# Up projection of a two-layer hybrid trunk: 512-column products of the high weights, low products apart, halves summed into SBUF

## The chip, the core and the metric

The kernel runs on one core of one Trainium2 chip. The metric is the device time of one execution in microseconds; each kernel is run several times and the median is taken. One execution is also recorded by the hardware profiler, and the rows below come from it.

Engines are named as in the profile: PE is TensorE's matmul, PEld its weight load, DVE is VectorE, ACT is ScalarE, POOL is GpSimd, SP is the queue that issues most transfers.

## What is computed

Two layers (DEPTH = 2) on 256 tokens of width 1024. Each layer has a mixing part with four groups of attention heads, and then the part that the change touches, a gated MLP with a causal depthwise convolution of width 3 over the tokens:

```python
h = rms_norm(x, ffn_norm[i])
u = causal_depthwise_conv(h @ w_up[i], conv_w[i], conv_b[i])     # w_up: 1024 x 5632
x = x + (jax.nn.silu(u[..., :D_FF]) * u[..., D_FF:]) @ w_down[i] # D_FF = 2816
x = x + (p[i] @ ple_proj[i]) * jax.nn.sigmoid(x @ ple_gate[i])
```

Inputs and output are f32.

## The kernel before

Everything stays in SBUF between stages; only weights stream in. To keep f32 accuracy with the faster product type fp32r, each operand is split into a high part (rounded to fp32r) and a low part (the rest), and a product is the sum of three: high x high, high x low, low x high. `split_product` (lines 897 to 902) issues these three matmuls into one PSUM region. For the MLP the activations stand transposed as `hT_h` and `hT_l`, 8 blocks of 128 rows by 256 tokens, and the weights are the stationary operand.

Weights come in units of 128x2048 f32. SP loads a unit into `raw` (six slots, line 348) once TensorE has released the unit six before it. ScalarE makes the high part `wh` (three slots, function `high`, line 567), when the unit has landed and TensorE has released the unit three before it. GpSimd makes the low part, `wl = raw - wh` (six slots, function `low`, line 438). TensorE waits for the low part and signals `w_used` with the last matmul of a unit.

The hidden width is cut into 11 steps of 256 gate and 256 value columns. A step has three units: two of `w_up` (the gate half and the value half) and one of `w_down`. TensorE's program runs `up(0)`, `up(1)`, `up(2)`, `down(0)`, and then in a hardware loop `up(s)`, `down(s - 2)` for s from 3 to 10, at the end `down(9)` and `down(10)`. So a down projection comes two steps behind its up projection.

- `up(s)`: for each half and each of two 128-column blocks `j`, eight split products of 256 columns (lines 1309 to 1312; L899, L900 and L901 in the profile): 96 matmuls. Outputs go to PSUM banks 4 and 5 in even steps, and 6 and 7 in odd ones, two blocks to a bank. It waits for `conv_done` of the step before the last.
- ScalarE's `mlp(s)`, in the order of its queue: `high` of the next step's two up units; four times tap 2 of the convolution with the bias (line 834), from PSUM into `cv`, which lies in `pb` or `pt`; silu of the gate half (842); the high part of the gated product, `gT_h` (848); `high` of the next down unit (851).
- VectorE's `mlp(s)`: four times tap 1, then four times tap 0 (line 1813, `scalar_tensor_tensor`: PSUM times a per-row weight plus `cv`, into `cv`), the gated product (1818), and the low part `gT_l` (1820).
- GpSimd runs `low` of the units in order and nothing else in this stage.
- `down(s)`: 24 matmuls of 512 columns into banks 0 to 3, with `gT_h` and `gT_l` stationary.

Each engine runs its own queue in order; semaphores named in `F` connect them. `hT`, the f32 activations of the mixing part, isn't read during the MLP.

Other lines that matter below: L1795 adds a projection to `x` (one PSUM and one SBUF input), L1661 scales latents in the mixing part (`scalar_tensor_tensor`, both tensors in SBUF), L1669 and L1648 are subtractions and additions of SBUF tensors, L494 are GpSimd's products for the rotary tables, L430 GpSimd's power for inverse roots.

## Time and profile before

| | us |
|---|---|
| median of 3 runs | 696.39 (696.35 to 697.73) |
| profiled execution | 696.44 |
| its span, first to last instruction | 694.6 |
| PE busy | 679.6 (98% of the span) |
| DVE, ACT, POOL busy | 347.9, 397.1, 392.5 |

The difference of 1.8 us between the profiled execution and its span lies outside of the recorded instructions. Busy time of PE is modelled: matmuls are pipelined, so single durations overlap, and the pace of a stream is read from start to start. Times within the trace count from the span's start.

### The profile page before, as it was taken

To read this page: it belongs to the slowest core of one execution; us is meant where nothing else is said; L and a number is where in the kernel's file an instruction comes from. 1 tells how busy PE (TensorE), PEld (TensorE's weight loads), DVE (VectorE), ACT (ScalarE), POOL (GpSimd) and SP (SyncE) were. 2 spreads that over 40 slices of the span, in tenths; PEclk is the share of its full clock that TensorE was granted. 3 is DMA by queue.
4 is the path that set the end of the run, shared out by engine and by line. 5 is a ranking of instruction groups with operands and counts; after the bars stand their busy time and mean duration, and the time that the engine had idled before them with its cause. 6 is when DMAs were issued, how large, how long until landed. Compare 5 with 4: busy or idle time off the path is not lost.

```text
span 694.6 us, 11414 instructions
## 1 busy us (share of the span) xinstructions
PE 679.6 (98%) x4452; PEld 614.3 (88%) x4452; DVE 347.9 (50%) x574; ACT 397.1 (57%) x582; POOL 392.5 (57%) x214
## 2 busy tenths in 40 slices
PE   6999999999999999999999999999999999999997
PEld 5988988799999999998879889878999999999985
DVE  5876867745333333335268587666363333333333
ACT  5659774565555555555355787746655555555542
POOL 5523201159888888887810232012798877777781
PEclk9999999999999999999999999999999999999999
DMA  8962131665555555553395322153555555555401
GB/s 292 378 217 61 61 122 63 219 199 182 182 184 183 188 188 190 192 193 113 103 307 199 132 94 78 62 179 125 182 183 184 187 182 193 190 190 193 163 30 61
DMA packets 74564, 115.05 MB, mean 166 GB/s; under 512 B 2464, under 2 KB 58400, under 8 KB 74272
## 3 DMA queue, kind: packets, MB, share of 16 engines
q1 hardware_dynamic: 73248, 111.75, 48.2%
q10 hardware_dynamic: 1280, 2.81, 1.1%
q8 instruction: 24, 0.39, 0.2%
q14 instruction: 12, 0.10, 0.1%
HBM read 113.51 MB, written 1.05 MB: 165 GB/s over the span
## 4 chain that ended last, share of the span: by engine, by line
PE 88%; DVE 5%; ACT 3%; DMA 2%; SPq 1%; issue 1%; POOL 0%; DVEq 0%; ACTq 0%
PE ps L899 24%; PE ps L900 24%; PE ps L901 24%; DMA raw<-w_in 2%; PE ps L988 2%; PE ps L1025 2%; PE ps L913 1%; DVE wl L1512 1%; PE ps L1008 1%; PE ps L979 1%; PE ps L953 1%; PE ps L1018 1%; DVE wl L1781 1%; SPq L297 1%; PE ps L1164 1%
## 5 line engine op out<-in xcount | busy, mean ns | idle before, releaser
L438 POOL TENSOR_TENSOR wl<-raw,wh 128x2048 fp32r<-128x2048 f32 (+1 forms) x72 | 324.5, 4539 | 87.3 <-ACT wh L567 87.3
L567 ACT ACTIVATE wh<-raw 128x2048 fp32r<-128x2048 f32 (+1 forms) x102 | 185.7, 1828 | 113.7 <-PE ps L901 107.2
L899 PE MATMUL ps<-hT_h,wh 128*128 128x256 f32 x752 | 214.0, 285 | 0.9 <-DVE wl L1512 0.8
L900 PE MATMUL ps<-hT_l,wh 128*128 128x256 f32 x752 | 213.0, 283 | 0.0
L901 PE MATMUL ps<-hT_h,wl 128*128 128x256 f32 x752 | 212.9, 283 | 0.0
L899 PEld LDWEIGHTS ps<-hT_h,wh 128*128 128x128 f32 x752 | 144.3, 192 | 2.9 <-DVE wl L1512 1.6
L900 PEld LDWEIGHTS ps<-hT_l,wh 128*128 128x128 f32 x752 | 144.4, 192 | 0.8
L901 PEld LDWEIGHTS ps<-hT_h,wl 128*128 128x128 f32 x752 | 144.4, 192 | 0.0
L1813 DVE SCALAR_TENSOR_TENSOR pb<-ps,conv,pb 128x255 f32<-128x255 f32 (+1 forms) x96 | 39.7, 475 | 109.1 <-ACT pb L834 108.9
L425 POOL TENSOR_SCALAR st<-st 128x2 f32<-128x2 f32 (+3 forms) x26 | 9.3, 359 | 148.7 <-ACT lat L626 74.6
L1813 DVE SCALAR_TENSOR_TENSOR pt<-ps,conv,pt 128x255 f32<-128x255 f32 (+1 forms) x80 | 33.0, 476 | 97.1 <-ACT pt L834 97.0
L899 PE MATMUL ps<-wh,hT_h 128*128 128x512 f32 (+1 forms) x220 | 80.3, 365 | 0.0
L901 PE MATMUL ps<-wh,hT_l 128*128 128x512 f32 (+1 forms) x220 | 79.0, 359 | 0.0
L900 PE MATMUL ps<-wl,hT_h 128*128 128x512 f32 (+1 forms) x220 | 78.9, 359 | 0.0
L899 PE MATMUL ps<-wh,gT_h 128*128 128x512 f32 x192 | 75.3, 392 | 0.0
L900 PE MATMUL ps<-wl,gT_h 128*128 128x512 f32 x192 | 75.0, 391 | 0.0
L901 PE MATMUL ps<-wh,gT_l 128*128 128x512 f32 x192 | 74.8, 390 | 0.0
L1512 DVE TENSOR_TENSOR wl<-raw,wh 128x2048 fp32r<-128x2048 f32 (+1 forms) x30 | 62.0, 2076 | 2.1 <-ACT wh L567 2.1
L901 PEld LDWEIGHTS ps<-wh,hT_l 128*128 128x128 f32 x220 | 41.6, 189 | 6.2
L900 PEld LDWEIGHTS ps<-wl,hT_h 128*128 128x128 f32 x220 | 41.6, 189 | 5.8
L899 PEld LDWEIGHTS ps<-wh,hT_h 128*128 128x128 f32 x220 | 41.6, 189 | 5.8
L901 PEld LDWEIGHTS ps<-wh,gT_l 128*128 128x128 f32 x192 | 36.1, 188 | 7.6
(270 smaller groups left out, 937.1 us busy)
## 6 DMA issues: line engine op xcount, KB each, us to landing
raw<-w_up SPq DMA_DIRECT2D x44, 1024.0 KB, 5.1
raw<-w_down SPq DMA_DIRECT2D x22, 1024.0 KB, 4.9
raw<-w_in SPq DMA_DIRECT2D x16, 1024.0 KB, 9.2
raw<-w_o SPq DMA_DIRECT2D x6, 1024.0 KB, 4.9
raw<-ple_gate SPq DMA_DIRECT2D x6, 1024.0 KB, 4.9
raw<-w_in SPq DMA_DIRECT2D x4, 704.0 KB, 5.8
ng<-norm_gains ACTq DMA_DIRECT2D x2, 1024.0 KB, 6.4
raw<-w_o SPq DMA_DIRECT2D x4, 512.0 KB, 3.4
```

What stands on the lines that cost most here:

```text
L297: eng.dma_start(sg[:], small_gains[layer].partition_broadcast(P)).then_inc(F["sg_landed"], 16)
L425: return pool.tensor_scalar(stat(a, n), stat(a, n), 1.0 / width, EPS, ALU.mult, ALU.add)
L438: pool.tensor_tensor(wl[:, slot, 0:n], raw[:, slot, 0:n], wh[:, u % RING, 0:n].bitcast(F32), ALU.subtract).then_inc(ffn_l_made, 1)
L567: act.activation(wh[:, u % RING, c:n], raw[:, slot, c:n], ACT.Copy).then_inc(h_made, 1)
L899: pe.matmul(dst, a_h, b_h, start=start, stop=False, skip_group_check=True)
L900: pe.matmul(dst, a_h, b_l, start=False, stop=False, skip_group_check=True)
L901: return pe.matmul(dst, a_l, b_h, start=False, stop=stop, skip_group_check=True)
L913: mm = pe.matmul(o, hT[:, k, tok], raw[:, slot, c], start=k == 0, stop=k == KT - 1, skip_group_check=True)
L988: pe.matmul(o, q(h)[:, P:SEQ], k(h)[:, 0:SEQ], start=(i == 0), stop=False, skip_group_check=True)
L1025: mm = pe.matmul(ps[:, bank, 256 + h * HD:256 + (h + 1) * HD], pt[:, c:c + P], v(h, k), start=(k == 0), stop=(k == TT - 1), skip_group_che ...
L1512: tt(wl[:, slot, c:n], raw[:, slot, c:n], wh[:, u % RING, c:n].bitcast(F32), ALU.subtract).then_inc(l_made, 1)
L1813: stt(o, ps[:, bank + half, j * 256:j * 256 + SEQ - d], conv[:, tap, f], o, ALU.mult, ALU.add).then_inc(F[name], 1)
```

## The change

The activations' high and low parts become one tile `hT_hl`, in which the high and the low 256 columns of a block lie side by side. For each half and block `j`, `up` now issues eight matmuls of 512 columns (high weights times both activation parts) and then eight of 256 columns (low weights times the high part). The left 256 columns of a PSUM bank collect high x high and low x high, the right 256 columns high x low. Each block has a bank of its own: banks 4 and 5 for the gate half and 6 and 7 for the value half, in every step.

The two halves of a bank have to be added. ScalarE copies the right halves of two banks into `up_l`, VectorE adds them to the left halves into `up_s` (both lie in `hT`), and the three taps of the convolution read `up_s` in place of PSUM. TensorE waits for `up_summed` of the step before, half by half, in place of `conv_done`. On VectorE the order is now sum, two taps 1, two taps 0 for the gate half, and the same for the value half; on ScalarE copy, two taps 2, copy, two taps 2.

```diff
@@ -137,6 +137,7 @@
     "group_out": 4, "group_sq": 8, "group_done": 4, "sb_z": 3, "sb_abs": 3, "sb_exp": 3,
     "sb_log": 3, "sb_soft": 3, "sp_high": 3, "sp_low": 3, "sb_minus": 3, "sb_probs": 3, "groups_T": 4, "mix_ready": 4, "mix_low": 4,
     "wo_done": 3, "x_mid": 4, "tap2": 4 * STEPS, "tap1": 4 * STEPS, "conv_done": 4 * STEPS,
+    "low_half": 2 * STEPS, "up_summed": 2 * STEPS,
     "silu": STEPS, "prod": STEPS, "g_high": STEPS, "g_low": STEPS, 
     "proj_done": 3, "pp_ready": 4, "down_done": 3, "x_mlp": 4, "gate_ready": 3, "sigmoid": 4, "ple_term": 4,
     "x_done": 4, "tables": 1, "sg_landed": 16, "uq_landed": 16, "uq2_landed": 16,
@@ -189,8 +190,8 @@
         with nc.sbuf_tensor("proj_h", [P, SLOT], F32R) as proj_h:
             pass
         hT = sb("hT", [P, KT, SEQ])
-        hT_h = sb("hT_h", [P, KT, SEQ], F32R)
-        hT_l = sb("hT_l", [P, KT, SEQ], F32R)
+        hT_hl = sb("hT_hl", [P, KT, 2, SEQ], F32R)
+        hT_h, hT_l = hT_hl[:, :, 0], hT_hl[:, :, 1]
         gT_h = sb("gT_h", [P, 2, 2, SEQ], F32R)
         gT_l = sb("gT_l", [P, 2, 2, SEQ], F32R)
         with nc.sbuf_tensor("pT_l", [P, 2, SEQ], F32R) as pT_l:
@@ -253,6 +254,7 @@
 
         mk = hT[:].rearrange("p k n -> p (k n)")[:, 0:TT * H * QK].rearrange(
             "p (t h n) -> p t h n", t=TT, h=H)
+        up_l, up_s = hT[:, 0:4, :], hT[:, 4:8, :]
         mq = lat[:, 0:768].rearrange("p (t h n) -> p t h n", t=TT, h=H)
         mkv = pr[:, 0].rearrange("p t (h n) -> p t h n", h=H)
 
@@ -821,7 +823,6 @@
 
                 def mlp(s, par, this, u, turn=0):
 
-                    bank = 4 + 2 * par
                     high(u, turn)
                     high(u + 1, turn)
 
@@ -829,10 +830,15 @@
                         act.wait_ge(F["g_low"], base["g_low"] + s - 1)
                     for half in range(2):
                         unit_done(act, layer, this + half, turn)
+                        if not (isinstance(s, int) and s < 1):
+                            act.wait_ge(F["up_summed"], base["up_summed"] + (s - 1) * 2 + half + 1)
+                        act.activation(up_l[:, 2 * half:2 * half + 2, :],
+                                       ps[:, 4 + 2 * half:6 + 2 * half, SEQ:512], ACT.Copy
+                                       ).then_inc(F["low_half"], 1)
+                        act.wait_ge(F["up_summed"], base["up_summed"] + s * 2 + half + 1)
                         for j in range(2):
                             f = bass.ds(s * 2 + (half * FT + j), 1)
-                            act.activation(cv[par][:, 2 * half + j, :],
-                                           ps[:, bank + half, j * 256:(j + 1) * 256],
+                            act.activation(cv[par][:, 2 * half + j, :], up_s[:, 2 * half + j, :],
                                            ACT.Identity, bias=conv[:, 3, f],
                                            scale=conv[:, 2, f]).then_inc(F["tap2"], 1)
                     down_early = isinstance(s, int) and s == 1
@@ -1278,16 +1284,14 @@
 
                 x_T(hn, AT_MIDDLE, ("hn_ready", 0), free="pp_ready")
 
-                def up(s, par, u, turn=0, first=False):
+                def up(s, u, turn=0, first=False):
 
                     for half in range(2):
                         slot, high = unit(u + half, turn)
-                        if half == 0:
-
-                            if not (isinstance(s, int) and s < 1):
-                                pe.wait_ge(F["conv_done"], base["conv_done"] + (s - 1) * 4)
+                        if not (isinstance(s, int) and s < 1):
+                            pe.wait_ge(F["up_summed"], base["up_summed"] + (s - 1) * 2 + half + 1)
                         for j in range(2):
-                            o = ps[:, 4 + 2 * par + half, j * 256:(j + 1) * 256]
+                            bank = 4 + 2 * half + j
                             cols = [slice(k * 256 + j * P, k * 256 + (j + 1) * P)
                                     for k in range(KT)]
                             if first and half == 0 and j == 0:
@@ -1296,20 +1300,24 @@
                                 for k, c in enumerate(cols):
                                     if k % 4 == 0:
                                         pe.wait_ge(F["xT_high"], base["xT_high"] + 7 + k // 4)
-                                    pe.matmul(o, wh[:, high, c], hT_h[:, k, :], start=k == 0,
-                                              stop=False, skip_group_check=True)
-                                    pe.matmul(o, wl[:, slot, c], hT_h[:, k, :], start=False,
-                                              stop=False, skip_group_check=True)
+                                    pe.matmul(ps[:, bank, 0:SEQ], wl[:, slot, c], hT_h[:, k, :],
+                                              start=k == 0, stop=False, skip_group_check=True)
                                 for k, c in enumerate(cols):
                                     if k % 4 == 0:
                                         pe.wait_ge(F["xT_low"], base["xT_low"] + 7 + k // 4)
-                                    pe.matmul(o, wh[:, high, c], hT_l[:, k, :], start=False,
-                                              stop=k == KT - 1, skip_group_check=True)
+                                    pe.matmul(ps[:, bank, :], wh[:, high, c],
+                                              hT_hl[:, k].rearrange("p a n -> p (a n)"),
+                                              start=False, stop=k == KT - 1,
+                                              skip_group_check=True)
                                 continue
                             for k, c in enumerate(cols):
-                                mm = split_product(o, wh[:, high, c], wl[:, slot, c],
-                                                   hT_h[:, k, :], hT_l[:, k, :], k == 0,
-                                                   k == KT - 1)
+                                pe.matmul(ps[:, bank, :], wh[:, high, c],
+                                          hT_hl[:, k].rearrange("p a n -> p (a n)"),
+                                          start=k == 0, stop=False, skip_group_check=True)
+                            for k, c in enumerate(cols):
+                                mm = pe.matmul(ps[:, bank, 0:SEQ], wl[:, slot, c], hT_h[:, k, :],
+                                               start=False, stop=k == KT - 1,
+                                               skip_group_check=True)
                         mm.then_inc(w_used, 1)
 
                 def down(s, par, u, first=False, last=False, turn=0):
@@ -1321,14 +1329,14 @@
                     wide(u, 2, 0, gT_h[:, par], gT_l[:, par], first, last,
                          name="down_done" if last else None, turn=turn)
 
-                up(0, 0, unit_gate(0), first=True)
-                up(1, 1, unit_gate(1))
-                up(2, 0, unit_gate(2))
+                up(0, unit_gate(0), first=True)
+                up(1, unit_gate(1))
+                up(2, unit_gate(2))
                 down(0, 0, unit_gate(2) + 2, first=True)
                 with pe.Fori(0, LOOPS) as turn:
                     for j in range(2):
                         s = LOOP_FROM + j
-                        up(turn * 2 + s, s % 2, unit_gate(s), turn)
+                        up(turn * 2 + s, unit_gate(s), turn)
                         down(turn * 2 + (s - 2), s % 2, unit_gate(s) + 2, turn=turn)
 
                 down(STEPS - 2, 1, U_AFTER)
@@ -1801,17 +1809,20 @@
 
 
                 def mlp(s, par):
-                    bank = 4 + 2 * par
-                    for tap, name, before in ((1, "tap1", "tap2"), (0, "conv_done", "tap1")):
-                        d = 2 - tap
-                        for i in range(4):
-                            half, j = divmod(i, 2)
-                            f = bass.ds(s * 2 + (half * FT + j), 1)
-                            o = cv[par][:, i, d:SEQ]
-
-                            dve.wait_ge(F[before], base[before] + s * 4 + (2 * half + 2 if tap else i + 1))
-                            stt(o, ps[:, bank + half, j * 256:j * 256 + SEQ - d],
-                                conv[:, tap, f], o, ALU.mult, ALU.add).then_inc(F[name], 1)
+                    for half in range(2):
+                        pair = slice(2 * half, 2 * half + 2)
+                        dve.wait_ge(F["low_half"], base["low_half"] + s * 2 + half + 1)
+                        tt(up_s[:, pair, :], ps[:, 4 + 2 * half:6 + 2 * half, 0:SEQ],
+                           up_l[:, pair, :], ALU.add).then_inc(F["up_summed"], 1)
+                        dve.wait_ge(F["up_summed"], base["up_summed"] + s * 2 + half + 1)
+                        for tap, name, before in ((1, "tap1", "tap2"), (0, "conv_done", "tap1")):
+                            d = 2 - tap
+                            for i in (2 * half, 2 * half + 1):
+                                f = bass.ds(s * 2 + (half * FT + i - 2 * half), 1)
+                                o = cv[par][:, i, d:SEQ]
+                                dve.wait_ge(F[before], base[before] + s * 4 + i + 1)
+                                stt(o, up_s[:, i, 0:SEQ - d], conv[:, tap, f], o, ALU.mult,
+                                    ALU.add).then_inc(F[name], 1)
                     dve.wait_ge(F["silu"], base["silu"] + s + 1)
                     dve.wait_ge(F["conv_done"], base["conv_done"] + s * 4 + 4)
                     g = cv[par][:, 0:2, :]
```

## Rows read from the trace of the kernel before

**Rows 1.** The page: busy us of each engine, share, instructions.

```profile
PE 679.6 (98%) x4452; PEld 614.3 (88%) x4452; DVE 347.9 (50%) x574; ACT 397.1 (57%) x582; POOL 392.5 (57%) x214
```

**Rows 2.** Stretches: length; busy PE, PEld, DVE, ACT, POOL; clock, DMA, GB/s.

```profile
19.08:137.90 118.82, 116.24 (x744) 102.04 (x743) 87.38 (x137) 80.76 (x161) 28.72 (x39) 1.00 0.46 156
...
172.82:308.66 135.84, 135.84 (x963) 128.19 (x962) 43.74 (x80) 69.79 (x72) 110.44 (x25) 1.00 0.55 186
```

**Rows 3.** Timeline of PE: start, length, engine, line, operation, tiles, shapes, count.

```profile
206.78 0.40 PE L899 MATMUL ps<-wh,gT_h 128*128 128x512 f32 x1
...
212.24 0.28 PE L899 MATMUL ps<-hT_h,wh 128*128 128x256 f32 x1
...
223.75 0.40 PE L899 MATMUL ps<-wh,gT_h 128*128 128x512 f32 x1
```

**Rows 4.** Timeline of POOL, one round and on; bracketed: idle time, releaser.

```profile
200.49 13.81 POOL L438 TENSOR_TENSOR wl<-raw,wh 128x2048 fp32r<-128x2048 f32 x3 [3.18 <-ACT wh L567]
217.48 9.21 POOL L438 TENSOR_TENSOR wl<-raw,wh 128x2048 fp32r<-128x2048 f32 x2 [3.18 <-ACT wh L567]
```

**Rows 5.** Timeline of ACT in the same round.

```profile
208.80 1.91 ACT L834 ACTIVATE pb<-ps,conv 128x256 f32<-128x256 f32 x4
...
214.97 0.63 ACT L848 ACTIVATE gT_h<-pb 128x512 fp32r<-128x512 f32 x1 [1.79 <-DVE pb L1818]
215.51 1.90 ACT L567 ACTIVATE wh<-raw 128x2048 fp32r<-128x2048 f32 x1
```

**Rows 6.** Timeline of DVE in the same round.

```profile
209.96 3.32 DVE L1813 SCALAR_TENSOR_TENSOR pb<-ps,conv,pb 128x255 f32<-128x255 f32 x8 [10.63 <-ACT pb L834]
213.39 1.46 DVE L1818 TENSOR_TENSOR pb<-pb 128x512 f32<-128x512 f32 x1
```

**Rows 7.** Timelines of DVE and POOL, steps 0 and 1 of layer 0.

```profile
153.28 0.69 DVE L1818 TENSOR_TENSOR pb<-pb 128x512 f32<-128x512 f32 x1
...
166.99 4.34 DVE L1820 TENSOR_TENSOR gT_l<-pt,gT_h 128x512 fp32r<-128x512 f32 x1 [0.70 <-ACT gT_h L848]
...
165.68 5.11 POOL L438 TENSOR_TENSOR wl<-raw,wh 128x2048 fp32r<-128x2048 f32 x1
```

**Rows 8.** L1813 (ns min/median/max); timelines of DVE and POOL at 320.

```profile
L1813 DVE SCALAR_TENSOR_TENSOR pb<-ps,conv,pb x96: 467/473/484, 146.9 to 656.1; 128x255 f32<-128x255 f32 x48, 128x254 f32<-128x254 f32 x48
...
321.12 0.69 DVE L1795 TENSOR_TENSOR x<-x,ps 128x512 f32<-128x512 f32 x1 [2.91 <-PE ps L901]
...
319.37 9.19 POOL L438 TENSOR_TENSOR wl<-raw,wh 128x2048 fp32r<-128x2048 f32 x2 [3.19 <-ACT wh L567]
```

**Rows 9.** Groups by line on ACT: count, busy us, mean ns, idle.

```profile
L834 ACT ACTIVATE pb<-ps,conv 128x256 f32<-128x256 f32 x48 | 23.1, 556 | 5.8 <-PE ps L901 5.8
...
L626 ACT ACTIVATE lat<-hn 128x256 f32<-128x256 f32 x16 | 6.5, 408 | 12.1 <-DVE hn L1593 10.1 <-DVE hn L1747 2.0
```

**Rows 10.** Timelines of DVE and POOL, L1661 in layer 0 and in layer 1.

```profile
25.44 0.62 DVE L1661 SCALAR_TENSOR_TENSOR pr<-pr,st,sg 128x192 f32<-128x192 f32 x1
...
23.39 2.46 POOL L494 TENSOR_TENSOR gc<-rope_c,sg 128x128 f32<-128x128 f32 x1
...
366.81 0.41 DVE L1661 SCALAR_TENSOR_TENSOR pr<-pr,st,sg 128x192 f32<-128x192 f32 x1
```

**Rows 11.** Timelines of DVE and POOL, L1669 in both layers.

```profile
27.51 1.02 DVE L1669 TENSOR_TENSOR uq_l<-uq,uq_h 128x768 fp32r<-128x768 f32 x1
28.46 0.95 DVE L1669 TENSOR_TENSOR ukv_l<-ukv,ukv_h 128x512 fp32r<-128x512 f32 x1
...
27.68 1.17 POOL L494 TENSOR_TENSOR gc<-rope_c,sg 128x128 f32<-128x128 f32 x1
...
369.19 0.68 DVE L1669 TENSOR_TENSOR ukv_l<-ukv,ukv_h 128x512 fp32r<-128x512 f32 x1
```

**Rows 12.** Timelines of DVE and POOL at 41.

```profile
41.73 0.42 DVE L1648 TENSOR_TENSOR lat<-tmp 128x256 f32<-128x256 f32 x1
...
41.44 3.02 POOL L430 TENSOR_TENSOR st<-st,neg_half 128x16 f32<-128x16 f32 x1
```

## The prediction

> **What bounds the kernel now.** I read the page first, then stretches, then one round of the loop engine by engine. The page puts PE at 98% of the span, all other engines far below [rows 1]. The stretch view shows where: in the eight loop rounds of layer 0, PE is busy for all 135.84 us, and POOL for 110.44 us, which is 81% [rows 2]. So TensorE sets this stage, and the reader should ask two things: how much the change takes off PE, and how far away POOL is.
>
> PE's round first [rows 3]. A down projection of 24 products of 512 columns runs from 206.78 to 212.24, 5.46 us or 227.5 ns each. The up projection of 96 products of 256 columns runs from 212.24 to 223.75, 11.51 us or 119.9 ns each. A round is 16.97 us.
>
> POOL's round next [rows 4]. Three subtractions that make wl, 13.81 us back to back (starts 4.59 apart, each 4.63 long), then 3.18 us of waiting for ScalarE. That is 16.99 us, the same as PE's. Call the three A, B, C: A is the low part of a down unit, B and C of the two up units. ScalarE makes A's high part at 215.51, after the gT_h copy at 214.97 [rows 5]; that copy waits for the product g at L1818, 213.39 to 214.85 [rows 6]. A's subtraction then ends at 217.48 + 4.63 = 222.11, and PE wants it at 223.75: 1.64 us of slack.
>
> The product is the row to stop at. It takes 1.46 us here but 0.69 us at 153.28, where POOL is idle. In step 1 POOL subtracts without a pause, and the L1820 subtraction, of the same size, takes 4.34 us: it starts at 166.99, POOL's instruction of 165.68 goes to 165.68 + 5.11 = 170.79, and L1820 ends 0.54 us behind that, at 171.33. That POOL instruction is itself 0.48 longer than the usual 4.63 [rows 7]. So one of the two stands still until the other is through. The 96 convolution taps of L1813 into pb run in the same stretches and never take more than 484 ns; L1795 takes 0.69 us in the middle of POOL's 319.37 to 328.56 [rows 8]. What tells them apart is their inputs: L1818 and L1820 read two tensors from SBUF, L1813 and L1795 one from PSUM and one from SBUF.
>
> **The change part by part.**
>
> *PE.* Per step 96 products of 256 columns become 32 of 512 and 32 of 256: 32 x 227.5 + 32 x 119.9 ns = 11.12 us against 11.51, a gain of 0.39 us, over 22 steps 8.6 us. The streamed columns are the same; 32 weight loads fall away. Nothing hides this gain as long as PE is the bound.
>
> *Two low-half copies on ScalarE, two sums on VectorE* per step, new. A copy of 128x512 from PSUM costs at most two of the 128x256 taps of L834, 1.1 us, a sum of 128x512 of one PSUM and one SBUF tensor 0.69 us like L1795 [rows 8, 9]. The sums have one SBUF input, so they don't meet POOL. The regrouping of hT_h and hT_l into one tile moves no work: the same eight writes per layer, ahead of the first product; with a dearer stride they would show there, once.
>
> *The taps.* Their source moves from PSUM to the SBUF tile up_s. The eight L1813 instructions per step now read two SBUF tensors. Is that instruction stopped by POOL as well? In layer 0 the L1661 instruction, the same operation on two SBUF tensors, runs against POOL's table products: 0.62 us, where in layer 1, with POOL quiet, it takes 0.41 [rows 10]. Yes. And who is next when several wait? At 27.51 VectorE starts L1669 and POOL's 27.68 product waits (1.17 us long, to 28.85, past L1669's end at 28.53). The second L1669 stands in the queue right behind, but it takes 0.95 us instead of 0.68: POOL went in between [rows 11]. They take turns. So every tap that meets a POOL subtraction in work, with another behind it, waits out a whole 4.6 us.
>
> *The waits.* The second sum stands behind the four taps of the first half in VectorE's queue, ScalarE's taps of the second half wait for that sum, and behind those stand silu, the gT_h copy, and A's high part. So POOL's next A waits for all of it, and PE's down waits for A. Before, the taps ran beside POOL and only the product met it.
>
> *The new round* goes around POOL and VectorE, counted from the start of A (ScalarE to VectorE 0.15, VectorE to ScalarE 0.12 [rows 5, 6]). B's and C's high parts (2 x 1.9 us), the low copy, the first sum and tap 2 put the first tap in the queue 5.9 to 6.4 us after A begins, in the middle of B. It runs after B, and C after it: A, B, tap, C take 13.81 + 0.25 = 14.06 us. Now POOL has nothing left. The other three taps of the first half and the sum end 1.75 us later (taps 0.40 apart, the sum 0.69). Then ScalarE's two taps and VectorE's four, 2.54 us; the product, 0.11 + 0.69; the gT_h copy, 0.12 + 0.54; A's high part, 1.90, and 0.07 to POOL: 7.72 us together. The round is 14.06 + 7.72 = 21.78 us against 16.98, so **+4.80 us per step**. PE's work of 16.58 us fits in and waits some 5 us each time for A, ahead of the down. Its new waits for up_summed are covered by that: the first sum is there 5.1 to 5.6 us after A begins, asked for after the down at 4.6 + 5.5 = 10.1; the second at 14.06 + 1.75 = 15.8, asked for at 15.7. The old wait for conv_done held nothing up.
>
> I take the same for all 22 steps: the first three have no earlier down to delay, but their lows queue as well, and the last step's chain lies open behind PE. 22 x 4.80 = 105.6 us. The profiled execution took 696.44 us (span 694.6), 0.05 above the median of 696.39: 696.4 + 105.6 = **802 us**.
>
> Unknown prices. No row has a tap on ScalarE from SBUF: between 0.41 (128x256 from SBUF, L626) and 0.56 (from PSUM, L834) [rows 9]; I took the upper, the same operation; the lower gives back up to 0.3 us per step, 7 us. No row has a 255-column tap from two SBUF tensors: L1661 with 192 columns is 0.41 long [rows 10], L1813 with 255 from PSUM 0.47, and eight of those start 0.41 apart [rows 6, 8]; I took 0.40 from start to start, and six of them in the chain at 0.33 give 9 us less, at 0.47 9 us more. The waits of a tap go from nothing to 4.6 us, treated as rivals below.
>
> How long POOL holds the other off can be doubted. POOL's power at 41.44 takes 3.02 us, and L1648, two SBUF inputs, runs inside it in 0.42 us [rows 12]: there the instruction's length did not count, only its reading of 16 columns. The subtractions read 2048 columns, and L1820 stood until their end, so I take their whole length. A rule speaks against the change here: the Trainium skill, "SBUF — State Buffer", section "Who interferes with whom", says that a VectorE instruction with two SBUF inputs and a GpSimd instruction that reads SBUF exclude each other for the whole instruction, the first to issue ahead. L1820 and L1661 agree with it, the power does not. By the rule the sum is 802 as well; by the power's row, if the subtractions held nothing, 697 (below).
>
> **The rivals.**
>
> *The taps don't meet POOL (the other side).* Then step chains stay short and PE's 0.39 us per step could come out: at best 696.4 - 8.6 = 687.8. But POOL's round stays: 13.81 + 3.18 = 16.99 us, without any PE in it, since the product waits for C. PE gains its 1.64 us of slack per layer at most and then waits for A; the sums and copies add about 1 us to the chain ahead of the product, covered by C. So 693 to 698. It decides where L1813 shows 0.47 us beside a busy POOL. Against it: L1661's 0.62 us.
>
> *VectorE keeps the turn.* If the four taps of a half go through in one go once POOL is out, C starts 1.6 us late instead of 0.25, and the second four wait for C: A to the end of C 15.4 us, then 1.5 for the taps, and 3.5 for product, copy and high part: 20.4, +3.4 per step, 771 us. For it: the taps have no wait between them. Against: the L1669 pair.
>
> *PE's clock falls in the new pauses.* In the before trace PE pauses little, 2.58 us in the 118.82 us from 19.08 on, and 1.00 is granted throughout [rows 2], which is 2.4 GHz. If a pause of 5 us takes it to 1.2 GHz for the down only, PE's 16.58 becomes 22.04, just over the round: +0.3 per step, 808. If it stayed there for the whole step, 33.2 us: +16 per step, about 1050. The Trainium skill, "TensorE: Matmul & The Clock Gate", section "HAM oscillation — how this bites in real kernels", describes a kernel whose pause in every round throttles every round; no run here shows it yet.
>
> **How the numbers follow.** Taking turns, with the unknown prices: 0.70, own range 785 to 818. VectorE keeps the turn: 0.12, 762 to 776. Clock down for most of a step: 0.04, above 850. Other additions, such as a second tap caught by A or the clock in the down: 0.06, up to 835. Taps free of POOL: 0.08, of which faster 0.03, within 0.2% 0.03, slower 0.02. The range 765 to 835 leaves out about 0.15. About 0.2% (1.4 us) is what a measurement of this kernel can tell from no change. Faster 0.03, same 0.03, slower 0.94.
>
> **What would show it.** PE products of 512 columns 227 ns apart in the up projection, 32 per step, none at 283 ns with hT_l alone. Per step two of the eight taps stretched, one to about 4 and one to about 5 us, the other six at 0.47. POOL waiting 7.7 us before A instead of 3.18, and its C lengthened by 0.3 us. PE waiting some 5 us per round for L438, ahead of L899 of a down, about 100 us in all; PE's share of the span near 84%. Wrong would be: taps of 0.47 us throughout beside POOL (then 697), four taps in a row behind one wait (771), a granted clock under 1.00 in the loop (808 and more), or PE waiting for up_summed rather than for wl.

## The result, and the profile after

The changed kernel takes 801.16 us (median of 4 runs, 800.42 to 803.46) against 696.37 for the kernel before, measured along with it (4 runs, 696.13 to 697.73). The ratio is 1.150, 95% interval 1.149 to 1.152. The profiled execution is the one of 800.42 us, with a span of 798.7.

The page of the changed kernel: busy us, share and instructions of each engine, and from its chain the engines and the lines. [rows 1] is the same line of before.

```profile
PE 704.9 (88%) x3748; PEld 598.1 (75%) x3748; DVE 510.2 (64%) x618; ACT 420.0 (53%) x626; POOL 390.9 (49%) x214
...
PE 38%; issue 26%; POOL 17%; DVE 9%; ACT 8%; DMA 1%; ACTq 0%; DVEq 0%; POOLq 0%; SPq 0%
POOL wl L440 17%; PE ps L905 7%; PE ps L907 7%; PE ps L906 7%; ACT wh L569 3%; PE ps L919 3%; PE ps L1314 2%; DVE pb L1824 2%; PE ps L994 1%; PE ps L1031 1%; PE ps L1318 1%; DVE hT L1815 1%; DVE wl L1520 1%; PE ps L1014 1%; DMA raw<-w_in 1%
```

PE is no longer the bound: 88% instead of 98%. POOL does the same work as before and takes the same time for it, but VectorE's busy time has grown by 162 us for 44 more instructions. The eight loop rounds of layer 0, which took 135.84 us [rows 2], now take 175.64 (columns as there):

```profile
179.67:355.31 175.64, 143.48 (x705) 120.92 (x705) 108.07 (x99) 82.60 (x92) 110.72 (x25) 0.93 0.44 147
```

PE idles for 32 us of it, and the clock granted to it is 0.93 on average where it was 1.00. Who waits for whom is in the waits (us in total, times, longest):

```profile
POOL wl L440 <- ACT wh L569: 191.1, 29, 8.4
DVE hT L1815 <- ACT hT L835: 105.6, 22, 5.9
ACT pb L841 <- DVE hT L1815: 103.2, 24, 9.2
...
PE ps L905 <- POOL wl L440: 58.9, 17, 4.8
```

One round, POOL first (timeline; the second fence shows the third of the three subtractions, C, by itself):

```profile
242.65 13.77 POOL L440 TENSOR_TENSOR wl<-raw,wh 128x2048 fp32r<-128x2048 f32 x3 [7.79 <-ACT wh L569]
264.20 9.10 POOL L440 TENSOR_TENSOR wl<-raw,wh 128x2048 fp32r<-128x2048 f32 x2 [7.79 <-ACT wh L569]
```

```profile
251.64 4.78 POOL L440 TENSOR_TENSOR wl<-raw,wh 128x2048 fp32r<-128x2048 f32 x1
```

POOL's three subtractions still take 13.8 us together, but it waits 7.79 us ahead of A where it waited 3.18 [rows 4]. VectorE in the same round:

```profile
246.68 0.69 DVE L1815 TENSOR_TENSOR hT<-ps,hT 128x512 f32<-128x512 f32 x1 [5.19 <-ACT hT L835]
248.30 3.65 DVE L1824 SCALAR_TENSOR_TENSOR pt<-hT,conv,pt 128x255 f32<-128x255 f32 x1 [0.93 <-ACT pt L841]
251.88 4.83 DVE L1824 SCALAR_TENSOR_TENSOR pt<-hT,conv,pt 128x255 f32<-128x255 f32 x1
257.41 0.68 DVE L1815 TENSOR_TENSOR hT<-ps,hT 128x512 f32<-128x512 f32 x1
259.01 1.76 DVE L1824 SCALAR_TENSOR_TENSOR pt<-hT,conv,pt 128x255 f32<-128x255 f32 x4 [0.92 <-ACT pt L841]
260.88 0.69 DVE L1829 TENSOR_TENSOR pt<-pt 128x512 f32<-128x512 f32 x1
262.36 0.69 DVE L1831 TENSOR_TENSOR gT_l<-pt,gT_h 128x512 fp32r<-128x512 f32 x1 [0.79 <-ACT gT_h L854]
```

The first tap begins 5.65 us after A does, while B is in work. It ends at 251.95, just behind the end of B and 0.31 us after the record of C begins; C's record is 0.2 us longer than those of A and B. The second tap begins at 251.88 and ends at 256.71, just behind the end of C, 251.64 + 4.78 = 256.42. The other taps, the sums and the product have their plain lengths. In the groups by form (us in total, mean ns) the 255-column taps, tap 1, carry all of it, since those of the gate half come first:

```profile
L1824 DVE SCALAR_TENSOR_TENSOR pb<-hT,conv,pb 128x255 f32<-128x255 f32 x48 | 98.4, 2074 | 21.1 <-ACT pb L841 21.0
...
L1824 DVE SCALAR_TENSOR_TENSOR pt<-hT,conv,pt 128x255 f32<-128x255 f32 x40 | 88.6, 2237 | 17.8 <-ACT pt L841 17.8
...
L1824 DVE SCALAR_TENSOR_TENSOR pb<-hT,conv,pb 128x254 f32<-128x254 f32 x48 | 20.8, 474 | 0.0
```

ScalarE sits behind the second sum, and A's high part comes last:

```profile
248.55 0.57 ACT L835 ACTIVATE hT<-ps 128x512 f32<-128x512 f32 x1
258.26 1.09 ACT L841 ACTIVATE pt<-hT,conv 128x256 f32<-128x256 f32 x2 [9.13 <-DVE hT L1815]
259.26 0.62 ACT L848 ACTIVATE pt<-pt 128x512 f32<-128x512 f32 x1
261.69 0.64 ACT L854 ACTIVATE gT_h<-pt 128x512 fp32r<-128x512 f32 x1 [1.81 <-DVE pt L1829]
262.23 5.70 ACT L569 ACTIVATE wh<-raw 128x2048 fp32r<-128x2048 f32 x3
```

The low half had been copied at 249.1; the sum that uses it starts at 257.41, since two stopped taps stand ahead of it. And PE:

```profile
247.21 0.79 PE L905 MATMUL ps<-wh,gT_h 128*128 128x512 f32 x1 [4.70 <-POOL wl L440]
...
249.08 0.63 PE L906 MATMUL ps<-wl,gT_h 128*128 128x512 f32 x1
249.51 0.63 PE L907 MATMUL ps<-wh,gT_l 128*128 128x512 f32 x1
...
253.09 0.39 PE L907 MATMUL ps<-wh,gT_l 128*128 128x512 f32 x1
253.31 0.39 PE L905 MATMUL ps<-wh,gT_h 128*128 128x512 f32 x1
...
254.67 1.98 PE L1314 MATMUL ps<-hT_hl,wh 128*128 128x512 f32 x8
256.49 1.11 PE L1318 MATMUL ps<-hT_hl,wl 128*128 128x256 f32 x8
257.44 2.00 PE L1314 MATMUL ps<-hT_hl,wh 128*128 128x512 f32 x8
```

The down projection waits 4.70 us for A. Its first products then stand 430 ns apart, its later ones 220 to 230, so it begins at the lower clock level, 1.2 GHz, and ends at 2.4: 7.46 us from 247.21 to 254.67, instead of 5.46 [rows 3], with a granted clock of 0.73 on average (columns as in [rows 2]):

```profile
247.21:254.67 7.46, 7.46 (x24) 5.98 (x25) 6.53 (x3) 1.57 (x3) 7.46 (x2) 0.73 0.00 0
```

The up projection runs at the predicted pace: (256.49 - 254.67) / 8 = 227.5 ns and (257.44 - 256.49) / 8 = 119 ns.

From the first product of one down projection to the next: the first one of layer 0 comes 6.85 us later than before, the step from it to the second is 24.31 us instead of 16.98, the seven after that 21.61 to 21.63, and the last one, down(10), starts at 371.24 instead of 319.56. That is 51.7 us in layer 0 and 103.9 by the same point of layer 1; the profiled executions differ by 800.42 - 696.44 = 104.0.

### The profile page after: what moved, and what is told of

Read it like the earlier page. It is cut to its first block, busy times and chain, and to the rows that moved or that the text cites. A ratio compares the mean times of both kernels' runs of the same rounds, so it can differ in the third digit from the quotient of the medians.

```text
span 798.7 us, 10204 instructions
## 1 busy us (share of the span) xinstructions
PE 704.9 (88%) x3748; PEld 598.1 (75%) x3748; DVE 510.2 (64%) x618; ACT 420.0 (53%) x626; POOL 390.9 (49%) x214
## 4 chain that ended last, share of the span: by engine, by line
PE 38%; issue 26%; POOL 17%; DVE 9%; ACT 8%; DMA 1%; ACTq 0%; DVEq 0%; POOLq 0%; SPq 0%
POOL wl L440 17%; PE ps L905 7%; PE ps L907 7%; PE ps L906 7%; ACT wh L569 3%; PE ps L919 3%; PE ps L1314 2%; DVE pb L1824 2%; PE ps L994 1%; PE ps L1031 1%; PE ps L1318 1%; DVE hT L1815 1%; DVE wl L1520 1%; PE ps L1014 1%; DMA raw<-w_in 1%
## 5 line engine op out<-in xcount | busy, mean ns | idle before, releaser
L1314 PE MATMUL ps<-hT_hl,wh 128*128 128x512 f32 x688 | 176.6, 400 | 12.5 <-POOL wl L440 12.0
L1314 PEld LDWEIGHTS ps<-hT_hl,wh 128*128 128x128 f32 x688 | 127.5, 193 | 37.6 <-POOL wl L440 8.4
L905 PE MATMUL ps<-wh,gT_h 128*128 128x512 f32 x192 | 86.0, 448 | 66.5 <-POOL wl L440 58.9
L1824 DVE SCALAR_TENSOR_TENSOR pb<-hT,conv,pb 128x255 f32<-128x255 f32 (+1 forms) x96 | 117.3, 1274 | 21.1 <-ACT pb L841 21.0
L1824 DVE SCALAR_TENSOR_TENSOR pt<-hT,conv,pt 128x255 f32<-128x255 f32 (+1 forms) x80 | 104.3, 1355 | 17.8 <-ACT pt L841 17.8
L905 PEld LDWEIGHTS ps<-wh,gT_h 128*128 128x128 f32 x192 | 41.6, 216 | 79.7 <-POOL wl L440 61.1
L1318 PEld LDWEIGHTS ps<-hT_hl,wl 128*128 128x128 f32 x688 | 95.9, 194 | 7.1
L1318 PE MATMUL ps<-hT_hl,wl 128*128 128x256 f32 x688 | 97.6, 286 | 0.0
L1815 DVE TENSOR_TENSOR hT<-ps,hT 128x512 f32<-128x512 f32 x44 | 30.1, 684 | 105.6 <-ACT hT L835 105.6
L905 PE MATMUL ps<-wh,hT_hl 128*128 128x512 f32 (+1 forms) x220 | 80.3, 365 | 0.0
L907 PE MATMUL ps<-wh,hT_hl 128*128 128x512 f32 (+1 forms) x220 | 79.0, 359 | 0.0
L906 PE MATMUL ps<-wl,hT_hl 128*128 128x512 f32 (+1 forms) x220 | 78.9, 359 | 0.0
L906 PEld LDWEIGHTS ps<-wl,gT_h 128*128 128x128 f32 x192 | 41.1, 214 | 8.5
```

Of the source, the lines that this page charges most:

```text
L905: pe.matmul(dst, a_h, b_h, start=start, stop=False, skip_group_check=True)
L906: pe.matmul(dst, a_h, b_l, start=False, stop=False, skip_group_check=True)
L907: return pe.matmul(dst, a_l, b_h, start=False, stop=stop, skip_group_check=True)
L1314: pe.matmul(ps[:, bank, :], wh[:, high, c], hT_hl[:, k].rearrange("p a n -> p (a n)"), start=k == 0, stop=False, skip_group_check=True)
L1318: mm = pe.matmul(ps[:, bank, 0:SEQ], wl[:, slot, c], hT_h[:, k, :], start=False, stop=k == KT - 1, skip_group_check=True)
L1815: tt(up_s[:, pair, :], ps[:, 4 + 2 * half:6 + 2 * half, 0:SEQ], up_l[:, pair, :], ALU.add).then_inc(F["up_summed"], 1)
```

## The experiments

The theory: the taps, which now read two SBUF tensors, and GpSimd's subtractions stop each other for whole instructions and take turns; what is queued behind the stopped taps makes A late, and POOL and PE wait for that. The rivals to be told apart: the regrouped products, halves and sums cost the time by themselves; the fall of the clock costs it; VectorE keeps its turn. The edits are shown without the semaphore increments.

**The sums back in PSUM.** All of the change stays but the place of the sum, so no tap has two SBUF inputs. TensorE then waits for the taps themselves ahead of each half.

```
-  tt(up_s[:, pair, :], ps[:, 4 + 2 * half:6 + 2 * half, 0:SEQ], up_l[:, pair, :], ALU.add)
+  summed = ps[:, 4 + 2 * half:6 + 2 * half, 0:SEQ]
+  tt(summed, summed, up_l[:, pair, :], ALU.add)
...  (both kinds of taps)
-  up_s[:, i, 0:SEQ - d]
+  ps[:, 4 + i, 0:SEQ - d]
...  (TensorE)
-  pe.wait_ge(F["up_summed"], base["up_summed"] + (s - 1) * 2 + half + 1)
+  pe.wait_ge(F["conv_done"], base["conv_done"] + (s - 1) * 4 + 2 * half + 2)
```

> The changed kernel with one thing moved: the sums are written back into the left halves in PSUM and the three taps read PSUM, as before the change; TensorE then waits for the taps (conv_done) in place of the sums. Products, copies, sums, order and every other instruction stay. Theory (taps with two SBUF inputs are stopped by GpSimd's subtractions): all taps take 0.47 us, no tap is stretched; a round is PE's 16.6 us plus some 0.6 us, since the gate half's banks are now held until its taps are done: 17.2 us, 696.4 + 22 x 0.2 = 701 us, between 693 and 712. Rival (the longer sequence copy, sum, taps, copy, sum, taps and the halved buffering cost the time, whatever the taps read): it stays at 785 to 805 us.

705.21 us (704.33 to 706.40, 4 runs), ratio to before 1.012, interval 1.010 to 1.014. The line of the taps (ns min/median/max) and POOL's timeline:

```profile
L1824 DVE SCALAR_TENSOR_TENSOR pb<-ps,conv,pb x96: 471/474/486, 149.6 to 667.4; 128x255 f32<-128x255 f32 x48, 128x254 f32<-128x254 f32 x48
```

```profile
239.39 13.78 POOL L440 TENSOR_TENSOR wl<-raw,wh 128x2048 fp32r<-128x2048 f32 x3 [3.50 <-ACT wh L569]
256.67 9.21 POOL L440 TENSOR_TENSOR wl<-raw,wh 128x2048 fp32r<-128x2048 f32 x2 [3.50 <-ACT wh L569]
```

No tap is over 486 ns, and POOL waits 3.50 us ahead of A instead of 7.79. So 96 of the 105 us hang on the place from which the taps read; the products, halves, copies and sums are all still there. The round is 17.28 us, and the kernel 4 us above the theory's 701; what closes that round two kernels below ask.

**The kernel before, with its taps moved to SBUF.** The other half of the pair: no regrouped product and no sum, only two ScalarE copies a step from PSUM into `up_s`, from which VectorE's taps read (one execution).

```
+  act.activation(up_s[:, 2 * half:2 * half + 2, :],
+                 ps[:, bank + half, :].rearrange("p (j n) -> p j n", j=2), ACT.Copy)
...
-  stt(o, ps[:, bank + half, j * 256:j * 256 + SEQ - d],
+  stt(o, up_s[:, i, 0:SEQ - d],
```

> The kernel before the change with one part of the change alone: ScalarE also copies the up projection's 128x512 of each half from PSUM to SBUF, and the taps 1 and 0 read the copy in place of PSUM. Products, banks, waits and the rest are as before. Theory: the first tap waits for the end of a subtraction in work, the second lets the next one through, the other six follow when GpSimd has run dry, then product, gT_h copy and the high part of the down unit: 14.06 + 6.2 = 20.3 us per round, +3.3, 696.4 + 22 x 3.3 = 769 us, between 755 and 785. Rival (the time of the change comes from the products, the banks or the sums): 0.6 us more on ScalarE per half only, 695 to 700 us.

763.74 us, with a round of 19.97 us.

```profile
L1817 DVE SCALAR_TENSOR_TENSOR pb<-hT,conv,pb x96: 468/473/4832, 147.1 to 723.8; 128x255 f32<-128x255 f32 x48, 128x254 f32<-128x254 f32 x48
```

```profile
232.62 13.83 POOL L439 TENSOR_TENSOR wl<-raw,wh 128x2048 fp32r<-128x2048 f32 x3 [6.08 <-ACT wh L568]
252.53 13.96 POOL L439 TENSOR_TENSOR wl<-raw,wh 128x2048 fp32r<-128x2048 f32 x3 [6.08 <-ACT wh L568]
```

The kernel before gets 67 us slower by the new source of VectorE's taps and the two copies that it needs; the kernel with its sums in PSUM has two copies a step as well and does not lose this. The same two taps of a step are stretched, to 3.97 and 4.82 us in the round at 232.62. What is left to the changed kernel's 801 is 37 us.

**Both sums ahead of the taps.** The changed kernel, with both copies, then both sums, then all taps, so that no sum is queued behind a stopped tap (one execution).

```
   (VectorE's sums of both halves first, behind ScalarE's two copies)
   for half in range(2):
       dve.wait_ge(F["low_half"], base["low_half"] + s * 2 + half + 1)
       tt(up_s[:, pair, :], ps[:, 4 + 2 * half:6 + 2 * half, 0:SEQ], up_l[:, pair, :], ALU.add)
+  for half in range(2):
       for tap, name, before in ((1, "tap1", "tap2"), (0, "conv_done", "tap1")):
```

> The changed kernel with the order of VectorE and ScalarE alone altered: both copies and both sums come ahead of the taps, so that the second sum and ScalarE's taps of the value half no longer stand behind the stopped taps of the gate half. Theory: still one tap of about 4 and one of about 5 us per step; after GpSimd's third subtraction only seven taps, the product, the gT_h copy and the high part remain: 14.06 + 6.2 = 20.2 us per round instead of 21.6, 801 - 22 x 1.4 = 770 us, between 760 and 780. That says how much of the loss is the queue behind the stopped taps. If the order costs nothing: 801 us.

762.01 us; a round is 19.96 us, as in the kernel before with its taps in SBUF.

```profile
232.45 13.92 POOL L440 TENSOR_TENSOR wl<-raw,wh 128x2048 fp32r<-128x2048 f32 x3 [6.08 <-ACT wh L569]
252.45 13.82 POOL L440 TENSOR_TENSOR wl<-raw,wh 128x2048 fp32r<-128x2048 f32 x3 [6.08 <-ACT wh L569]
```

So the two kernels together split the loss: the stopped taps alone make the round 19.97, and the second sum behind them, with ScalarE's taps behind that, adds 1.65 us a round, 36 us over 22 steps; the times of the two kernels differ by 39.

**GpSimd only writes.** Its subtraction is cut to 16 columns, and a memset fills the rest with zeros, so the low parts of these weights are left out of the result but for 16 columns (one execution).

```
-  pool.tensor_tensor(wl[:, slot, 0:n], raw[:, slot, 0:n], wh[:, u % RING, 0:n].bitcast(F32), ALU.subtract)
+  pool.tensor_tensor(wl[:, slot, 0:16], raw[:, slot, 0:16], wh[:, u % RING, 0:16].bitcast(F32), ALU.subtract)
+  pool.memset(wl[:, slot, 16:n].bitcast(F32), 0.0)
```

> The changed kernel, but GpSimd in this stage computes only the first 16 columns of each low part and fills the other 2032 with zeros by a memset, which reads nothing from SBUF. The low parts of the weights of the MLP and the gate are left out of the result. Theory: no tap is stretched, even where it overlaps the memset, since only GpSimd's reading stops VectorE; GpSimd is also shorter, some 2 to 2.5 us per unit; PE sets the round again at 16.6 us: 686 to 692 us. Rival (the chain of copies, sums and taps sets the round by its own length): a round stays near 20 us or more, 760 us and up.

691.85 us, a round of 16.61 us. In the loop the memsets no longer stand beside taps, and GpSimd needs 2 us a unit instead of 4.6, so that time shows what the change is worth with GpSimd's subtractions out of the way, and not that a memset stops nobody. For that there is one row of step 1, where the product, with two SBUF inputs, runs inside a memset at its plain 0.69 us (4.66 in the changed kernel at the same place):

```profile
168.08 1.80 POOL L442 MEMSET wl<- 128x2032 f32 x1
168.39 0.69 DVE L1829 TENSOR_TENSOR pt<-pt 128x512 f32<-128x512 f32 x1 [1.05 <-ACT pt L848]
```

**Subtractions in halves.** The changed kernel with each low part made by two subtractions of 1,024 columns (one execution).

```
-  pool.tensor_tensor(wl[:, slot, 0:n], raw[:, slot, 0:n], ...)
+  for c in range(0, n, n // 2):
+      last = pool.tensor_tensor(wl[:, slot, c:c + n // 2], raw[:, slot, c:c + n // 2], ...)
```

> The changed kernel, with each of GpSimd's low parts made by two subtractions of 1,024 columns instead of one of 2,048. If a tap that meets a subtraction is stopped until that subtraction ends and then goes ahead of the next, a step has some four taps stretched to about 2.0 to 2.4 us instead of two stretched to 3.65 and 4.83, and the round stays near 21.6 us: about 800 us (790 to 808). If VectorE, once it has run, kept its turn, only one tap in each run of taps would be stretched, by half as much, and the round would come near 20.4 us: about 771 us or less.

798.20 us, a round of 21.62 us.

```profile
L1826 DVE SCALAR_TENSOR_TENSOR pb<-hT,conv,pb x96: 469/484/2618, 150.0 to 758.3; 128x255 f32<-128x255 f32 x48, 128x254 f32<-128x254 f32 x48
```

```profile
247.22 9.22 DVE L1826 SCALAR_TENSOR_TENSOR pt<-hT,conv,pt 128x255 f32<-128x255 f32 x4 [0.93 <-ACT pt L843]
...
241.54 14.62 POOL L441 TENSOR_TENSOR wl<-raw,wh 128x1024 fp32r<-128x1024 f32 x6 [7.00 <-ACT wh L571]
```

The longest tap falls from 4.83 to 2.62 us, the four taps of the gate half still take 9.2 us together, and the round stays. A tap waits out one subtraction and then goes ahead of the next, at either length; had VectorE kept its turn, three of the four would have followed the first at once.

**PE kept busy.** The changed kernel with zero products in the pause ahead of each down projection of the loop (one execution).

```
...  (TensorE, in `down`, but for the first and the last two; `zero_r` is a tile of zeros)
+  for n in range(20):
+      pe.matmul(ps[:, n % 4, :], zero_r[:], hT_hl[:, n % KT].rearrange("p a n -> p (a n)"),
+                start=False, stop=False, skip_group_check=True)
```

> The changed kernel with twenty 512-column products of zero weights, about 4.5 us, into banks 0 to 3 ahead of each down projection of the loop, so that TensorE has no long pause there; they change no sum. If the falls of TensorE's clock cost the round nothing, because GpSimd's low parts and what they wait for close it, the clock stays at 1.00 through the loop, the round stays at 21.6 us and the time at 801 us (797 to 806). If the falls do cost, the round gives back up to the 2.5 us by which a slowed down projection is longer, 22 times: down to about 746 us.

804.42 us, a round of 21.74 us. The stretch of the eight loop rounds, and PE ahead of one down projection:

```profile
178.53:355.14 176.61, 172.81 (x865) 144.01 (x865) 109.37 (x99) 82.47 (x92) 111.69 (x25) 1.00 0.45 149
```

```profile
241.43 4.82 PE L1329 MATMUL ps<-hT_hl,zero_r 128*128 128x512 f32 x20
246.45 0.50 PE L907 MATMUL ps<-wh,gT_h 128*128 128x512 f32 x1 [0.20 <-POOL wl L441]
```

The clock is 1.00 now and PE busy for 172.81 of 176.61 us, and nothing is gained; a down projection still begins when A is done, and that is once in 21.7 us. The clock's fall costs the loop of the changed kernel nothing. The kernel is even 3 us slower: its rounds are 0.12 us longer, and the last down projections of the two layers, which have no such products ahead of them, take 7.68 and 7.89 us where the changed kernel has 6.92 and 5.58.

**The gate half ahead of the second high part, sums in PSUM.** Two kernels ask what closes the round of 17.28 us. The first puts ScalarE's copy and taps of the gate half ahead of its high part of the second up unit.

```
   high(u, turn)
-  high(u + 1, turn)
   for half in range(2):
+      if half:
+          high(u + 1, turn)
       unit_done(act, layer, this + half, turn)
```

> The changed kernel with its sums written back to PSUM and both kinds of taps reading them there, as before, and with ScalarE's copy and taps of the gate half put ahead of its high part of the step's second up unit. No tap is stretched. The theory has the round closed by GpSimd: three low parts of 13.8 us, then its wait for the product and the high part of the next down unit, 3.2 us: 17.0 us a round, about 696 us (692 to 700). The rival, that TensorE's wait for the sums of the step before still closes the round, leaves it at 17.3 us and 703 to 707 us.

695.07 us (694.50 to 696.75, 9 runs), ratio to before 0.998, interval 0.997 to 0.9995. POOL at the end of the loop:

```profile
285.23 13.78 POOL L440 TENSOR_TENSOR wl<-raw,wh 128x2048 fp32r<-128x2048 f32 x3 [3.18 <-ACT wh L569]
302.20 13.78 POOL L440 TENSOR_TENSOR wl<-raw,wh 128x2048 fp32r<-128x2048 f32 x3 [3.19 <-ACT wh L569]
```

The round is 16.61 us three times, then 16.80, and 16.97 from then on: 13.78 + 3.19, POOL's own round as before [rows 4].

**The down unit's high part early as well.** The second makes the high part of the down unit ahead of silu from step 1 on.

```
-  down_early = isinstance(s, int) and s == 1
+  down_early = not (isinstance(s, int) and s < 1)
```

> The same, and in each step from the second on the high part of the down unit is made ahead of silu and the split of the product, so that GpSimd's first low part waits for neither. The theory has GpSimd's wait shrink until TensorE's own work closes the round: 48 products of 227 ns, 32 of 120 ns per half pair and a down projection of 5.5 us make 16.6 us a round, about 688 us (685 to 693). The rival: the product and its low part then meet GpSimd's next subtraction and wait it out, which puts the down projection later by up to 4.5 us and leaves the round at 17 us or over: 696 us or more.

In the expectation it is 32 products of 227 ns, not 48, that add up to 16.6 us. The kernel takes 700.81 us (699.15 to 702.63, 6 runs), ratio 1.0065, interval 1.0047 to 1.0082. The time came out as the rival had it, and not by its mechanism. The loop went as the theory says, PE without a gap and 16.61 us a round in all eight rounds, although the product or its low part now meets a subtraction in each step. The loss is behind the loop: the last product stands beside a subtraction and takes 4.65 us, and the last two down projections begin 8.8 us apart. In layer 1 the very last one also runs in part at 1.2 GHz and takes 7.20 us instead of 5.44.

```profile
172.52:305.42 132.90, 132.90 (x706) 114.70 (x705) 82.19 (x99) 78.63 (x90) 114.81 (x25) 1.00 0.57 189
```

```profile
313.09 4.58 POOL L440 TENSOR_TENSOR wl<-raw,wh 128x2048 fp32r<-128x2048 f32 x1 [0.85 <-ACT wh L569]
...
313.56 4.65 DVE L1830 TENSOR_TENSOR pb<-pb 128x512 f32<-128x512 f32 x1 [2.19 <-ACT pb L849]
```

**The last step left as it was.** The same, with the last step's early high part undone.

```
-  down_early = not (isinstance(s, int) and s < 1)
+  down_early = not (isinstance(s, int) and s in (0, STEPS - 1))
...  (the last two steps written out behind the loop)
-  with act.Fori(0, LOOPS) as turn:
+  with act.Fori(0, LOOPS - 1) as turn:
```

> The kernel that makes the high part of the down unit early and keeps its sums in PSUM, with the last step's high part put back behind its product, so that no GpSimd subtraction stands beside that product. If the 8.8 us between the last two down projections came from that product alone (stretched from 0.69 to 4.65 us), they stand 5.5 us apart again, the loop keeps 16.6 us a round, and a layer gains about 3.2 us: 692 us (689 to 695). The rival, that the early high part costs elsewhere too, leaves it above 696 us.

691.04 us (690.83 to 692.95, 5 runs) against 697.82 for the kernel before, measured along with it (9 runs), ratio 0.991, interval 0.990 to 0.993: better than both kernels. The last product still meets the end of a subtraction and takes 1.97 us, not 0.69, but the last two down projections stand 5.4 us apart.

```profile
173.01:305.92 132.91, 132.91 (x707) 114.71 (x705) 81.50 (x96) 77.54 (x88) 111.73 (x25) 1.00 0.56 190
```

```profile
313.01 1.97 DVE L1832 TENSOR_TENSOR pb<-pb 128x512 f32<-128x512 f32 x1
```

## Why the prediction was right, and where it was not

**PE's gain**, 0.39 us a step. Right: where PE closes the round, as with GpSimd's reads out of the way, it is 16.61 us against 16.98. Over a kernel it was put too high, at 8.6 us for 22 steps: in the kernel with the last step left as it was, the eight loop rounds of each layer give 0.37 us each, 5.9 in all, and the three up projections ahead of them give none (down(0) starts 79.98 us behind the first product of the mixing part's output in layer 0, and 79.83 in the kernel before).

**The taps meet POOL.** Right, and shown from both sides: the changed kernel without it takes 705 us, the kernel before with it 764. The Trainium skill, "SBUF — State Buffer", section "Who interferes with whom", sees contention between a VectorE instruction with two SBUF inputs and a GpSimd instruction that reads SBUF, and none with one that only writes; the product inside the memset, 0.69 us, agrees with the second half too.

**They take turns.** Right: two taps stretched, to 3.65 and 4.83 us ("about 4 and about 5"), six plain; with halved subtractions the stretched taps are half as long and the round is the same. The 771 us of the rival did not come.

**The round**, predicted 21.78, is 21.62 on average; the one shown is 21.55. Term by term, from 242.65 to 264.20: A, B, tap, C end at 256.42, 13.77 us against 14.06, since A and B start 4.48 and 4.51 us ahead of what follows them, where 4.59 was taken, and C's record is 4.78 long, where 4.63 + 0.25 was taken; three taps and the sum to 258.09, 1.67 against 1.75; the second taps to 260.77, 2.68 against 2.54; then the product 0.80, the gT_h copy 0.66 and the high part 1.97, as predicted. ScalarE's tap from SBUF, whose price was open, takes 594 ns (mean of line 841 into `pb`), above both bounds of 0.41 and 0.56; it is worth less than 0.1 us a round. That the queue behind the stopped taps matters, and not the taps alone, was part of the chain; the kernel with both sums first puts 1.65 us a round to it. The first tap came 5.65 us after A, not 5.9 to 6.4; it met B all the same.

**The sum**, 22 x 4.80 = 105.6 us, came out at 104.0 (802 us predicted, 801.16 measured), closer than its parts, which missed both ways; that much is luck. The first three steps of a layer gave 13.1 us in layer 0 and 13.4 in layer 1, where 14.4 was taken. The seven loop rounds behind them gave 4.64 each, 32.5 a layer, where 33.6 was taken. The last step, to the end of its down projection, gave 6.5 and 5.1, where 4.8 was taken. The remaining 1.1 us stand ahead of the first MLP, in a part that the change leaves alone: the first product of the mixing part's output starts at 94.07 instead of 92.98, and in the nine kernels of the experiments, with the same mixing part, between 92.39 and 94.86.

**PE's clock.** This step missed. The prediction took the clock to stay at 1.00, and gave a clock under 1.00 in the loop as a sign that it would be wrong, at 808 us and more. The clock did fall: 11 of the 16 loop down projections ran in part at 1.2 GHz and took 6.9 to 8.0 us instead of 5.5. But the round did not move, and the kernel with PE kept busy shows why: PE is not in the chain that closes the round. With a down projection of 8 us PE's work is 11.1 + 8 = 19 us, still under 21.6, and the longer product only fills the pause. For a clock at 1.2 GHz through the whole down projection, 10.9 us, the rival's sum of 22.04 would have held; it rose before the projection was through. Behind the loop the fall did cost something: the last down projection of layer 0, with no POOL wait behind it to hide in, took 6.92 us instead of 5.44, 1.5 of the 104 us. The Trainium skill, "TensorE: Matmul & The Clock Gate", section "HAM oscillation — how this bites in real kernels", tells of a clock that falls in every round's pause; the trace agrees for 11 rounds of 16, and in none of them did it move the round.

**PE's waits and share.** Both missed, for that reason: 58.9 us for wl ahead of a down projection, 12.0 ahead of an up projection and 7.6 for gT_l are 78.5, not some 100, and the share is 88%, not 84. PE is busy for 704.9 us here and for 681.1 with the sums in PSUM, with the same 3,748 products: the 23.8 us between them go mainly to the slowed products (PE is busy for 54.8 us at 1.2 GHz here, and for none there), and 78.5 + 23.8 is about the 100 that were expected as waits.

**POOL** waits 7.79 us ahead of A, predicted 7.7, and C is 0.2 us longer, predicted 0.3.

**The rival of the other side** had 693 to 698 us if the taps did not meet POOL, with POOL's own round as the floor. The sums in PSUM, with the gate half early, are that case: 695.07 us and a round of 16.97. In the plain variant of it, at 705, TensorE also waits for the taps of the step before, 20 times and 7.5 us in all by the waits; the floor alone was not the whole price there.

## What to carry to other kernels

Ahead of moving an operand from PSUM to SBUF, count the SBUF inputs of the VectorE instruction that reads it and look at what GpSimd runs at that time: a tap of 0.47 us cost up to 4.8, and what stood queued behind the stopped taps made over a third of the loss. A gain on the bounding engine is worth only the slack of the next one; here POOL's 16.97 us stood behind PE's 16.98, and the 0.37 us a step came out, with POOL's work whole, only when what POOL waits for was moved up too. Halving the long instruction did not help against this, as turns are taken per instruction.

## What the runs showed that was not expected

In the loop of the changed kernel the granted clock fell in or just behind pauses of PE of 2.35 to 4.76 us, but not at each: with pauses of 3.38 us ahead of them some down projections ran at 2.4 GHz throughout, and with one of 2.84 us another began at 1.2. Why it did in the one and not in the other is open.

Raising TensorE's clock from 0.93 to 1.00 in the loop gained nothing, though TensorE had bounded the kernel before the change: 801.16 us with the one, 804.42 with the other.

A stopped product does no harm as long as its result has slack. In the last kernel VectorE is busy for 81.50 us of the loop's eight rounds, against 71.95 us of 134.52 with the high part made late, and it is the faster one.
